# Loading the small vectors as rows and turning them once, in a one-core diffusion trunk layer

## The chip, the cores and the metric

The kernel runs on one core of one Trainium2 chip. Its time is device time in microseconds (us) of one execution of the program; times of several executions are given by their median. One more execution was recorded by the hardware profiler, and all rows below come from it.

## The reference, cut to what matters

The program is one inference step of one trunk layer: token mixing by softmax attention and gated linear attention side by side, then 16 experts that choose their tokens. It has 256 context tokens and 1024 latent tokens with D = 1024, in float32. What the change touches is the opening, where two conditioning vectors are turned into six modulation vectors each, and where small gain vectors are read.

```python
mod_ctx = jax.nn.silu(c_ctx)[None, :] @ w_mod[l] + b_mod[l]      # w_mod (1024, 6144), b_mod (6144,)
mod_lat = jax.nn.silu(c) @ w_mod[l] + b_mod[l]
sh_m, sc_m, gt_m, sh_f, sc_f, gt_f = jnp.split(mod[:, None, :], 6, axis=-1)
h = rms_norm(x, g_pre_mix) * (1.0 + sc_m) + sh_m                 # then proj = h @ w_in
q_a = rms_norm(q_a.reshape(B, T, N_HEADS, HEAD_DIM), g_q)        # and k_a with g_k
x = x + gt_m * rms_norm(mix, g_post_mix)
h = rms_norm(x, g_pre_ffn) * (1.0 + sc_f) + sh_f                 # then the experts
```

g_gla scales the output of the gated linear attention. c_ctx, c, g_pre_mix, g_post_mix and g_pre_ffn are 1024 long, g_gla 256, g_q and g_k 128.

## The kernel before, in words

Each engine has its own program, and they meet on semaphores. Stages follow one another; the opening is built by `sp_front` (SyncE's queue of loads), `pe_front` (TensorE), `act_front` (ScalarE), `dve_front` (VectorE) and `pool_front` (GpSimd). A vector of 1024 is kept "as columns": element k*128 + p lies in partition p at column k, so that it can be a per-partition scale or bias of turned activations.

**The small vectors.** ScalarE's queue first loads the 128x128 identity, then c_ctx and c straight into columns (`cT`, L427, 1024 elements of four bytes each), then b_mod twice, into partition 0 and 1 of `brow` (L429). ScalarE waits for the two conditioning vectors, applies Silu (L431) and copies the result to `cS4` (L433). TensorE waits for the identity and both b_mod rows (`bias_landed`), turns `brow` in forty pieces of 128 columns (L336) into PSUM, and VectorE keeps these 80 columns as `bcol` (L546). g_pre_mix, g_q and g_k (the latter two as rows broadcast to all partitions) are on SyncE's queue at L298, between unit 3's weights and the k/v projection's weights; g_post_mix, g_pre_ffn and g_gla come later on that queue (L313), among the rope tables, the cached keys and values, the router's weights and others.

**The modulation units.** The modulation's weights come in units of 512 columns, 2 MB each (L210). Units 0 to 3 (shift and scale of the token mixing) are computed before any projection, the other six between projections. For one unit, TensorE runs 16 products of 128x512 into PSUM bank 2 (`unit`, L348), ScalarE copies the bank to SBUF (`keep_part`, L445), and eight matmuls, two instructions for each of four, give the unit's columns (`columns`, L357). A unit's product waits for ScalarE's copy of the one before. Units 0 and 1 use weight slots 0 and 1, and units 2 and 3 two slots of their own; their loads wait until unit 0's weights have landed. ScalarE's release of slot 0, right after its copy of unit 0, is what SyncE waits for before the k/v projection's weights.

**The tokens.** GpSimd loads three tiles of 128 tokens (L515) after unit 0's weights have landed, and tiles 3 and 4 after it has computed the reciprocal root of the first three. ScalarE's loop is, for unit u below 3, first `square_x(u)` (L439, the sum of squares of token tile u) and then `keep_part(u)`:

```python
for u in range(PRE):
    if u < 3:
        square_x(u)
    keep_part(u)
```

VectorE scales the tile (L552), TensorE turns it (L367), and ScalarE and VectorE apply scale and shift as they keep it (L456, L568). VectorE first adds `bcol` to the columns of units 0 to 3 (L560) and multiplies by g_pre_mix (L586); ahead of these it waits for `consts_landed`. Then come 30 projections of a token tile by 512 columns (L228), 16 matmuls each: ten of k/v, twenty of q. Between them the heads are normed with g_q or g_k (L613) and turned (L387).

Of the kernel before, what the change touches and what calls it, by code (L numbers as in the profile page):

```python
# [17 lines left out]
ACT = mybir.ActivationFunctionType  # L18
# [58 lines left out]
def build_program(nc, x_prompt, x_sample, cache_k, cache_v, state_gla_fwd, state_gla_bwd, c, c_ctx,  # L77
# [5 lines left out]
    with ctx:  # L83
# [153 lines left out]

        cT = work(16, at=0).rearrange("p (k j) -> p k j", j=2)
        brow = R1[0:2, 0:5 * D]
        x_t = [work(D, at=64)] + [work(D) for _ in range(2)]  # L240
# [19 lines left out]
        INTO_Q = PRE + 3  # L260
        N_CONST, N_CACHE = 3 * 16, 12 * 16
        late = dict(zip((3, 5, 7, 13, 17, 21), range(PRE, NU)))
# [24 lines left out]
        def sp_front(sp):  # L287
            for u in range(PRE):
                load_unit(sp, u)
                if u == 1:  # L290

                    sp.wait_ge(w_full[slot[0]], w_ready[0])
            for dst, src in (
                (gv[:, 0, :], g_pre_mix[0].rearrange("(k p) -> p k", p=P)),
                (gqk[:, 0, :], g_q[0:1, :].broadcast_to([P, HD])),
                (gqk[:, 1, :], g_k[0:1, :].broadcast_to([P, HD])),
            ):
                sp.dma_start(dst, src, allow_slow_non_contiguous=True).then_inc(S("consts_landed"), 16)  # L298
            load_unit(sp, kv_u)
            n = 0  # L300
            for dst, src in (
                (cos_t, k_rope[0].rearrange("(t p) f -> p t f", p=P)),
                (sin_t, k_rope[1].rearrange("(t p) f -> p t f", p=P)),
                *((ck[:, g, :, :], cache_k[0, 0, g].rearrange("(b p) d -> p b d", p=P)) for g in range(HKV)),
                *((vv[:, 0:4, g * HD:(g + 1) * HD], cache_v[0, 0, g].rearrange("(b p) d -> p b d", p=P)) for g in range(HKV)),
                (gv[:, 1, :], g_post_mix[0].rearrange("(k p) -> p k", p=P)),
                (gv[:, 2, :], g_pre_ffn[0].rearrange("(k p) -> p k", p=P)),
                (keep[:, :], k_keep),
                (ggT[:, :], g_gla[0].rearrange("(k p) -> p k", p=P)),
                (w_lr[:, :, :], win[:, C_LR:C_LR + 2 * RANK].rearrange("(k p) n -> p k n", p=P)),  # L310
                (wr[:, 0:KD * NE].rearrange("p (k n) -> p k n", k=KD), w_router[0].rearrange("(k p) n -> p k n", p=P)),
            ):
                sp.dma_start(dst, src, allow_slow_non_contiguous=True).then_inc(S("cache_landed"), 16)  # L313
                n += 16
# [18 lines left out]
        def pe_front(pe):  # L333
            pe.wait_ge(S("bias_landed"), 48)
            for n in range(40):
                m = pe.transpose(ps[:, 3 * BANK + 2 * n:3 * BANK + 2 * n + 2], brow[:, n * P:(n + 1) * P], ident[0:2, 0:2])  # L336
            m.then_inc(S("mod_columns"), 1)
            pe.wait_ge(S("cond_ready"), 2)
# [13 lines left out]
            def columns(u):  # L352
                pe.wait_ge(S("mod_row_kept"), u + 1)
                pe.wait_ge(S("mod_columns_kept"), 1 if u < PRE else u - 1)
                for n in range(4):
                    o = 3 * BANK + 80 + 8 * u + 2 * n
                    m = pe.matmul(ps[:, o:o + 2], part(u)[:, n * P:(n + 1) * P], sel, start=True, stop=True)  # L357
# [66 lines left out]
        def act_front(act, ch):  # L424
            act.dma_start(ident[:, :], k_ident).then_inc(S("bias_landed"), 16)
            for dst, src in ((cT[:, :, 0], c_ctx.rearrange("(k p) -> p k", p=P)), (cT[:, :, 1], c[0].rearrange("(k p) -> p k", p=P))):
                act.dma_start(dst, src, allow_slow_non_contiguous=True).then_inc(S("cond_landed"), 16)  # L427
            for r in range(2):
                act.dma_start(brow[r:r + 1, :], b_mod[0:1, 0:5 * D]).then_inc(S("bias_landed"), 16)  # L429
            act.wait_ge(S("cond_landed"), 32)  # L430
            ch(act.activation(cS[:, :, :], cT, ACT.Silu))  # L431
            act.wait_ge(S("cond_ready"), 1)
# [108 lines left out]
        def dve_front(dve, ch):  # L541
            ch(dve.memset(varq, 1.0))
            dve.wait_ge(S("bias_landed"), 48)
            ch(dve.tensor_reduce(sel, ident[:, :].rearrange("p (c m) -> p m c", c=4)[:, 0:2, :], AX, ALU.add))
            dve.wait_ge(S("mod_columns"), 1)
            dve.tensor_copy(bcol, ps[:, 3 * BANK:3 * BANK + 80].rearrange("p (n j) -> p n j", j=2)).then_inc(S("mod_columns_kept"), 1)  # L546

# [9 lines left out]
            def columns(lo, hi):  # L557
                dve.wait_ge(S("mod_columns"), hi + 1)
                o = 3 * BANK + 80
                ch(dve.tensor_tensor(modT[:, 4 * lo:4 * hi, :], ps[:, o + 8 * lo:o + 8 * hi].rearrange("p (a b) -> p a b", b=2), bcol[:, 4 * lo:4 * hi, :], ALU.add))  # L560
# [21 lines left out]
            scale_x(1)  # L582
            dve.wait_ge(S("consts_landed"), N_CONST)
            columns(0, PRE)

            ch(dve.scalar_tensor_tensor(A1[:, :, :], modT[:, 8:16, :], 1.0, g(0), ALU.add, ALU.mult))  # L586
            dve.sem_inc(S("mod_columns_kept"), 1)
            keep_x(0)
            for n, (u, t) in enumerate(qkv_steps):
# [1480 lines left out]
        pick = WK[0:2, 8 * D + BLK:8 * D + BLK + 2 * P].rearrange("p (j n) -> p j n", j=2)  # L2070
        ROWS_LANDED = 48 + 4 * 16

# [629 lines left out]
```

## Time and profile before

| | us |
|---|---|
| three timed runs, median (lowest to highest) | 2744.28 (2743.43 to 2747.47) |
| profiled execution, its own time | 2748.2 |
| span of its instructions | 2746.3 |
| TensorE busy | 2598.4 (95%) |
| VectorE busy | 1616.3 (59%) |
| ScalarE busy | 1229.2 (45%) |
| GpSimd busy | 236.4 (9%) |

The span runs from the first instruction to the last; all starts below are counted from its begin. PE is TensorE's matmuls, PEld its weight loads, DVE VectorE, ACT ScalarE, POOL GpSimd and SP SyncE; a q behind the name (ACTq) means its queue of DMA issues. A piece of the chain that names a DMA is the time in which the chain waited for that load. Mean granted TensorE clock over the span: 0.978 of full speed.

### The profile page before, as it was taken

The page shows a single profiled execution, that of the slowest core. Times are in us where ns is not written, and L with a number is a line of the kernel's source. Part 1 is how long each engine was busy: PE and PEld are TensorE (multiplying, and loading weights), DVE is VectorE, ACT ScalarE, POOL GpSimd, SP SyncE. Part 2 cuts the span into 40 slices and gives each one's busy share as a digit, 9 for nine tenths or more (in the row PEclk, how much of TensorE's full clock was granted, in tenths as well). Part 3 has the DMA queues.
Part 4 walks back from the last instruction along what each step waited for, and adds up shares of the span by engine and source line. Part 5 has one row for each costly group of instructions (what it writes and reads, how often), then busy time and mean ns, then how long its engine had stood idle before and what let it go on. Part 6 is the DMA issues. An engine that isn't in the chain of part 4 may idle for free.

```text
span 2746.3 us, 36001 instructions
## 1 busy us (share of the span) xinstructions
PE 2598.4 (95%) x14310; PEld 1921.1 (70%) x14310; DVE 1616.3 (59%) x2489; ACT 1229.2 (45%) x1950; POOL 236.4 (9%) x257
## 2 busy tenths in 40 slices
PE   5999799999999999999999999997799999999993
PEld 3444488888788767575767888884577777777772
DVE  1655666666433355757566344556676777777774
ACT  2411354454433233534343332342576767666663
POOL 1211100000000000000001000000010101111012
PEclk9999899999999999999999999998899999999997
DMA  9311000000100300101011300434688898989876
GB/s 295 127 63 60 1 1 0 0 0 0 62 31 16 129 16 1 54 1 54 1 39 51 107 31 31 169 115 172 238 291 310 280 323 281 313 284 313 287 265 209
DMA packets 181911, 344.75 MB, mean 126 GB/s; under 512 B 14744, under 2 KB 42904, under 8 KB 181758
## 3 DMA queue, kind: packets, MB, share of 16 engines
q1 hardware_dynamic: 170060, 314.23, 32.3%
q0 software_dynamic: 9472, 28.32, 4.0%
q8 instruction: 104, 1.70, 0.3%
q10 hardware_dynamic: 2228, 0.11, 0.1%
q14 instruction: 47, 0.39, 0.0%
HBM read 304.37 MB, written 38.27 MB: 125 GB/s over the span
## 4 chain that ended last, share of the span: by engine, by line
PE 66%; issue 22%; DMA 7%; DVE 2%; ACT 1%; POOL 0%; POOLq 0%; ACTq 0%; SPq 0%; DVEq 0%
PE ps L906 16%; PE ps L228 8%; DMA ffn_scratch<-WK 6%; PE ps L1260 6%; PE ps L741 6%; PE ps L1212 5%; PE ps L701 5%; PE ps L1807 4%; PE ps L726 3%; PE ps L1323 2%; PE ps L1306 1%; PE ps L1226 1%; PE ps L2350 1%; PE ps L348 1%; PE ps L1283 1%
## 5 line engine op out<-in xcount | busy, mean ns | idle before, releaser
L2429 ACT ACTIVATE RWr<-R 128x1024 fp32r<-128x1024 f32 x384 | 377.7, 1054 | 72.1 <-PE ps L2350 69.4
L2524 DVE TENSOR_TENSOR W_low<-R,RWr 128x1024 fp32r<-128x1024 f32 x256 | 301.6, 1221 | 84.4 <-ACT RWr L2429 82.4
L2350 PE MATMUL ps<-RWr,R1r 128*128 128x512 f32 x1024 | 329.6, 396 | 6.0 <-DVE R1r L2512 4.3
L906 PE MATMUL ps<-W_high,tile_high 128*128 128x512 f32 x640 | 250.9, 392 | 7.7 <-DVE W_low L984 7.2
L906 PE MATMUL ps<-W_high,tile_low 128*128 128x512 f32 x640 | 250.2, 391 | 0.0
L906 PE MATMUL ps<-W_low,tile_high 128*128 128x512 f32 x640 | 250.2, 391 | 0.0
L228 PE MATMUL ps<-RW,R 128*128 128x512 f32 (+1 forms) x640 | 247.3, 539 | 0.0
L2350 PEld LDWEIGHTS ps<-RWr,R1r 128*128 128x128 f32 x1024 | 192.9, 188 | 58.3 <-issue 14.2
L976 DVE TENSOR_TENSOR tile_low<-R,tile_high 128x1024 fp32r<-128x1024 f32 x80 | 97.9, 1224 | 162.2 <-ACT tile_high L932 162.0
L228 PEld LDWEIGHTS ps<-RW,R 128*128 128x128 f32 x640 | 118.5, 190 | 104.4 <-issue 100.4
L2524 DVE TENSOR_TENSOR tile_high<-R,RWr 128x1024 fp32r<-128x1024 f32 x128 | 150.9, 1221 | 29.9 <-ACT RWr L2429 29.6
L2350 PE MATMUL ps<-RWr,R3r 128*128 128x512 f32 x512 | 166.7, 397 | 0.0
L766 DVE TENSOR_REDUCE st<-ps 128x1 f32<-128x1536 f32 (+1 forms) x80 | 119.2, 1490 | 69.9 <-PE ps L701 69.7
L1260 PE MATMUL ps<-R3r 128*128 128x512 f32 x480 | 157.5, 399 | 2.7 <-issue 2.7
L2350 PE MATMUL ps<-W_low,R1r 128*128 128x512 f32 x384 | 150.4, 392 | 0.0
L932 ACT ACTIVATE tile_high<-R 128x1024 fp32r<-128x1024 f32 x80 | 84.5, 1056 | 143.2 <-PE ps L906 142.8
L701 PE MATMUL ps<-R3r,W_high 128*128 128x512 f32 (+1 forms) x416 | 139.7, 417 | 5.1 <-DVE RW L784 1.7
L906 PEld LDWEIGHTS ps<-W_high,tile_high 128*128 128x128 f32 x640 | 120.7, 189 | 33.5 <-issue 7.8
L1212 PE MATMUL ps<-R,RW 128*128 128x512 f32 (+1 forms) x384 | 140.5, 521 | 0.0
L906 PEld LDWEIGHTS ps<-W_low,tile_high 128*128 128x128 f32 x640 | 121.0, 189 | 25.4
L906 PEld LDWEIGHTS ps<-W_high,tile_low 128*128 128x128 f32 x640 | 120.9, 189 | 25.4
L2369 PE MATMUL ps<-R 128*32 128x256 f32 x2048 | 119.0, 385 | 1.5 <-POOLq L223 1.5
(320 smaller groups left out, 4580.7 us busy)
## 6 DMA issues: line engine op xcount, KB each, us to landing
R<-in_w_dram SPq DMA_DIRECT2D x96, 2048.0 KB, 13.4
RW<-in_w_in_dram SPq DMA_DIRECT2D x11, 1024.0 KB, 5.5
R<-in_w_mod_dram SPq DMA_DIRECT2D x5, 2048.0 KB, 12.8
RW<-in_w_in_dram SPq DMA_DIRECT2D x5, 2048.0 KB, 7.9
RW<-in_w_mod_dram SPq DMA_DIRECT2D x4, 2048.0 KB, 11.5
WK<-in_w_mod_dram SPq DMA_DIRECT2D x3, 2048.0 KB, 8.1
mix_scratch<-R SPq DMA_DIRECT2D x10, 512.0 KB, 2.6
R<-mix_scratch SPq DMA_DIRECT2D x10, 512.0 KB, 6.7
```

Of the source, the lines that this page charges most:

```text
L228: m = pe.matmul(out, lhs(k), Wslot[slot][:, k, off:off + width], start=(k == 0), stop=(k == KD - 1))
L701: m = pe.matmul(ps[:, sset(k) + c0:sset(k) + c0 + w], qst[g][a][:, j * P:(j + 1) * P], kT[b][:, g, k0 + c0:k0 + c0 + w], start=(n == 0), s ...
L741: m = pe.matmul(bank(6 + q % 2, 2 * P), vv[:, v0 + b, g * HD:(g + 1) * HD], pT[q % 2][:, b, :], start=(b == 0), stop=(b == nk - 1))
L766: ch(dve.tensor_reduce(mxa[:, b:b + 1], ps[:, sset(k):sset(k) + tile_plan(T)[0] * P], AX, ALU.max))
L906: i = pe.matmul(bank(m % 4), Tsplit[a][:, m % 2, k, :], Wsplit[b][:, k, :], start=(k == 0 and n == 0), stop=(k == KD - 1 and n == 2))
L1212: m = pe.matmul(bank((2 if n == 1 else 0) + a, w), Wslot[gla_u % 2][:, k, a * DK:(a + 1) * DK], hT[:, k, c0:c0 + w], start=(k == 0), stop= ...
L1260: m = pe.matmul(bank(2 + n % 2), half[a][s][:, k % 4, :], w[b][:, k, :], start=(k == 0 and z == 0), stop=(k == KD - 1 and z == 2))
L1807: m = pe.matmul(bank(b), x[i][:, k, :], w[j][:, k, :], start=(k == 0 and n == 0), stop=(k == KD - 1 and n == 2))
L2350: m = pe.matmul(bank(bank_of(e, i, j)), stat[a][:, k, :], w[b][:, k % 2, :], start=(k == 0 and z == 0), stop=(k == KD - 1 and z == 2))
L2369: m = pe.matmul(ps[c_ * CAP_CTX:(c_ + 1) * CAP_CTX, 4 * BANK + cols:4 * BANK + cols + CQ], x, pair_raw[i][c_ // 2][:, k, (c_ % 2) * CQ:(c_ ...
L2429: act.activation(ring_high[n % RING], pair_raw[i][j][:, 2 * q:2 * q + 2, :], ACT.Copy).then_inc(S("weights_high"), 1)
L2524: dve.tensor_tensor(ring_low[n % RING], pair_raw[i][j][:, 2 * q:2 * q + 2, :], ring_high[n % RING].bitcast(F32), ALU.subtract).then_inc(S( ...
```

## The change

All 1024-long vectors, b_mod's first 5120 elements and g_gla are loaded as rows of 128 elements, one under the other, into 82 partitions of `vrows`, by seven loads on ScalarE's queue: 8 rows of c_ctx, 8 of c, 40 of b_mod, 8 each of the three gains, 2 of g_gla. TensorE turns the whole 82x128 once into PSUM (`vcols`). ScalarE reads the first 16 columns for Silu; VectorE, after ScalarE is done, copies the gains' columns to `gv` and `ggT` and b_mod's columns, each twice, to `bcol`. The two broadcasts of g_q and g_k move from SyncE's queue to ScalarE's, behind the seven loads and ahead of Silu. VectorE's wait for them moves behind the sum of units 0 to 3 and the product with g_pre_mix. The units' columns in PSUM bank 3 start at 96 in place of 80.

```diff
--- before.py
+++ after.py
@@ -235,8 +235,9 @@
 
 
 
-        cT = work(16, at=0).rearrange("p (k j) -> p k j", j=2)
-        brow = R1[0:2, 0:5 * D]
+        used[0] = 16
+        NV = 2 * KD + 40 + 3 * KD + 2
+        vrows, vcols = R1[0:NV, 0:P], ps[:, 3 * BANK:3 * BANK + NV]
         x_t = [work(D, at=64)] + [work(D) for _ in range(2)]
         xn_t = [work(D) for _ in range(2)]
         sq_t = work(D)
@@ -258,7 +259,7 @@
         NU = 5 * D // BLK
         PRE = 2 * D // BLK
         INTO_Q = PRE + 3
-        N_CONST, N_CACHE = 3 * 16, 12 * 16
+        N_CONST, N_CACHE = 2 * 16, 9 * 16
         late = dict(zip((3, 5, 7, 13, 17, 21), range(PRE, NU)))
 
         wk_ = R3[:, 2 * HKV * (N_PAST + N_LAT + N_CTX):]
@@ -290,12 +291,6 @@
                 if u == 1:
 
                     sp.wait_ge(w_full[slot[0]], w_ready[0])
-            for dst, src in (
-                (gv[:, 0, :], g_pre_mix[0].rearrange("(k p) -> p k", p=P)),
-                (gqk[:, 0, :], g_q[0:1, :].broadcast_to([P, HD])),
-                (gqk[:, 1, :], g_k[0:1, :].broadcast_to([P, HD])),
-            ):
-                sp.dma_start(dst, src, allow_slow_non_contiguous=True).then_inc(S("consts_landed"), 16)
             load_unit(sp, kv_u)
             n = 0
             for dst, src in (
@@ -303,10 +298,7 @@
                 (sin_t, k_rope[1].rearrange("(t p) f -> p t f", p=P)),
                 *((ck[:, g, :, :], cache_k[0, 0, g].rearrange("(b p) d -> p b d", p=P)) for g in range(HKV)),
                 *((vv[:, 0:4, g * HD:(g + 1) * HD], cache_v[0, 0, g].rearrange("(b p) d -> p b d", p=P)) for g in range(HKV)),
-                (gv[:, 1, :], g_post_mix[0].rearrange("(k p) -> p k", p=P)),
-                (gv[:, 2, :], g_pre_ffn[0].rearrange("(k p) -> p k", p=P)),
                 (keep[:, :], k_keep),
-                (ggT[:, :], g_gla[0].rearrange("(k p) -> p k", p=P)),
                 (w_lr[:, :, :], win[:, C_LR:C_LR + 2 * RANK].rearrange("(k p) n -> p k n", p=P)),
                 (wr[:, 0:KD * NE].rearrange("p (k n) -> p k n", k=KD), w_router[0].rearrange("(k p) n -> p k n", p=P)),
             ):
@@ -331,10 +323,8 @@
                 load_unit(sp, u)
 
         def pe_front(pe):
-            pe.wait_ge(S("bias_landed"), 48)
-            for n in range(40):
-                m = pe.transpose(ps[:, 3 * BANK + 2 * n:3 * BANK + 2 * n + 2], brow[:, n * P:(n + 1) * P], ident[0:2, 0:2])
-            m.then_inc(S("mod_columns"), 1)
+            pe.wait_ge(S("bias_landed"), 16 * 8)
+            pe.transpose(vcols, vrows, ident[0:NV, 0:NV]).then_inc(S("mod_columns"), 1)
             pe.wait_ge(S("cond_ready"), 2)
 
             def unit(u):
@@ -353,7 +343,7 @@
                 pe.wait_ge(S("mod_row_kept"), u + 1)
                 pe.wait_ge(S("mod_columns_kept"), 1 if u < PRE else u - 1)
                 for n in range(4):
-                    o = 3 * BANK + 80 + 8 * u + 2 * n
+                    o = 3 * BANK + 96 + 8 * u + 2 * n
                     m = pe.matmul(ps[:, o:o + 2], part(u)[:, n * P:(n + 1) * P], sel, start=True, stop=True)
                 m.then_inc(S("mod_columns"), 1)
 
@@ -423,12 +413,14 @@
 
         def act_front(act, ch):
             act.dma_start(ident[:, :], k_ident).then_inc(S("bias_landed"), 16)
-            for dst, src in ((cT[:, :, 0], c_ctx.rearrange("(k p) -> p k", p=P)), (cT[:, :, 1], c[0].rearrange("(k p) -> p k", p=P))):
-                act.dma_start(dst, src, allow_slow_non_contiguous=True).then_inc(S("cond_landed"), 16)
-            for r in range(2):
-                act.dma_start(brow[r:r + 1, :], b_mod[0:1, 0:5 * D]).then_inc(S("bias_landed"), 16)
-            act.wait_ge(S("cond_landed"), 32)
-            ch(act.activation(cS[:, :, :], cT, ACT.Silu))
+            r0 = 0
+            for src, n in ((c_ctx, KD), (c[0], KD), (b_mod[0, 0:5 * D], 40), (g_pre_mix[0], KD), (g_post_mix[0], KD), (g_pre_ffn[0], KD), (g_gla[0], 2)):
+                act.dma_start(vrows[r0:r0 + n, :], src.rearrange("(k p) -> k p", p=P)).then_inc(S("bias_landed"), 16)
+                r0 += n
+            for n, src in enumerate((g_q, g_k)):
+                act.dma_start(gqk[:, n, :], src[0:1, :].broadcast_to([P, HD])).then_inc(S("consts_landed"), 16)
+            act.wait_ge(S("mod_columns"), 1)
+            ch(act.activation(cS[:, :, :].rearrange("p k j -> p j k"), vcols[:, 0:2 * KD].rearrange("p (j k) -> p j k", j=2), ACT.Silu))
             act.wait_ge(S("cond_ready"), 1)
             act.activation(cS4[:, :, 0:2], cS[:, :, :], ACT.Copy).then_inc(S("cond_ready"), 1)
 
@@ -540,10 +532,13 @@
 
         def dve_front(dve, ch):
             ch(dve.memset(varq, 1.0))
-            dve.wait_ge(S("bias_landed"), 48)
+            dve.wait_ge(S("bias_landed"), 16 * 8)
             ch(dve.tensor_reduce(sel, ident[:, :].rearrange("p (c m) -> p m c", c=4)[:, 0:2, :], AX, ALU.add))
             dve.wait_ge(S("mod_columns"), 1)
-            dve.tensor_copy(bcol, ps[:, 3 * BANK:3 * BANK + 80].rearrange("p (n j) -> p n j", j=2)).then_inc(S("mod_columns_kept"), 1)
+            dve.wait_ge(S("cond_ready"), 2)
+            ch(dve.tensor_copy(gv[:, :, :].rearrange("p n k -> p (n k)"), vcols[:, 56:80]))
+            ch(dve.tensor_copy(ggT[:, :], vcols[:, 80:82]))
+            dve.tensor_copy(bcol, vcols[:, 2 * KD:2 * KD + 40].unsqueeze(2).broadcast_to([P, 40, 2])).then_inc(S("mod_columns_kept"), 1)
 
             def scale_x(t):
                 dve.wait_ge(S("x_rstd"), t + 1)
@@ -556,7 +551,7 @@
 
             def columns(lo, hi):
                 dve.wait_ge(S("mod_columns"), hi + 1)
-                o = 3 * BANK + 80
+                o = 3 * BANK + 96
                 ch(dve.tensor_tensor(modT[:, 4 * lo:4 * hi, :], ps[:, o + 8 * lo:o + 8 * hi].rearrange("p (a b) -> p a b", b=2), bcol[:, 4 * lo:4 * hi, :], ALU.add))
                 dve.sem_inc(S("mod_columns_kept"), 1)
 
@@ -580,11 +575,11 @@
 
             scale_x(0)
             scale_x(1)
-            dve.wait_ge(S("consts_landed"), N_CONST)
             columns(0, PRE)
 
             ch(dve.scalar_tensor_tensor(A1[:, :, :], modT[:, 8:16, :], 1.0, g(0), ALU.add, ALU.mult))
             dve.sem_inc(S("mod_columns_kept"), 1)
+            dve.wait_ge(S("consts_landed"), N_CONST)
             keep_x(0)
             for n, (u, t) in enumerate(qkv_steps):
                 if n + 1 < NT:
@@ -2068,7 +2063,7 @@
 
         row_b, row_g = R3[0:2, 9 * D:10 * D], WK[0:2, 9 * D:10 * D]
         pick = WK[0:2, 8 * D + BLK:8 * D + BLK + 2 * P].rearrange("p (j n) -> p j n", j=2)
-        ROWS_LANDED = 48 + 4 * 16
+        ROWS_LANDED = 16 * 8 + 4 * 16
 
         def dve_topk(dve, ch):
             begin(dve, "dve", 8)
```

## Rows read from the trace of the kernel before

**Rows 1.** The page's busy tenths in 40 equal slices of the span, TensorE's row.
```profile
PE   5999799999999999999999999997799999999993
```

**Rows 2.** Chain that ended last, 0 to 120 us: start us, length us, what.
```profile
...
8.44 15.35 DMA R<-in_b_mod_dram
...
23.83 4.42 PE ps L336 x40
28.26 3.62 PE ps L348 x16
...
31.89 0.60 ACT R L445
...
40.57 3.32 PE ps L348 x16
...
44.56 1.05 PE ps L357 x8
45.61 1.90 PE ps L348 x16
...
53.29 6.87 PE ps L228 x16
...
```

**Rows 3.** Timeline: start us, length us, engine, line, operation, count.
```profile
...
0.73 0.45 ACTq L425 DMA_DIRECT2D ident<-in_k_ident_dram  x1
...
1.85 0.76 ACTq L427 DMA_DIRECT2D WK<-in_c_dram  x1
...
9.25 2.44 SPq L210 DMA_DIRECT2D R<-in_w_mod_dram  x2
9.91 1.32 POOL L515 DMA_DIRECT2D WK<-in_x_prompt_dram  x2 [8.58 <-DMA RW<-in_w_mod_dram]
...
11.73 10.69 SPq L298 DMA_DIRECT2D gv<-in_g_pre_mix_dram  x1
...
22.94 1.04 ACT L439 ACTIVATE WK<-WK 128x1024 f32<-128x1024 f32 x1
...
23.89 0.19 ACT L439 ACTIVATION_READ_ACCUMULATOR WK<-WK 128x1 f32 x1
...
31.94 0.38 SPq L210 DMA_DIRECT2D RW<-in_w_in_dram  x1
...
40.54 1.15 POOL L515 DMA_DIRECT2D WK<-in_x_sample_dram  x2
...
```

**Rows 4.** DMA issues, 0 to 60 us: count, KB each, us from issue to landing.
```profile
...
w_lr<-in_w_in_dram SPq DMA_DIRECT2D x1, 128.0 KB, 2.9
...
gqk<-in_g_q_dram SPq DMA_DIRECT2D x1, 64.0 KB, 8.5
...
WK<-in_c_dram ACTq DMA_DIRECT2D x1, 4.0 KB, 20.7
...
```

**Rows 5.** The same of narrow windows: units 0, 2, 3, token tile 0, k/v weights.
```profile
RW<-in_w_mod_dram SPq DMA_DIRECT2D x1, 2048.0 KB, 8.5
...
R<-in_w_mod_dram SPq DMA_DIRECT2D x1, 2048.0 KB, 16.7
...
R<-in_w_mod_dram SPq DMA_DIRECT2D x1, 2048.0 KB, 21.7
WK<-in_x_prompt_dram POOLq DMA_DIRECT2D x1, 512.0 KB, 7.2
...
RW<-in_w_in_dram SPq DMA_DIRECT2D x1, 2048.0 KB, 7.9
```

**Rows 6.** Stretches: busy us (count) of five engines, granted clock, DMA share, GB/s.
```profile
8.00:14.00 6.00, 0.00 (x0) 0.00 (x0) 0.00 (x0) 1.28 (x1) 1.84 (x3) 1.00 1.10 348
...
21.00:29.00 8.00, 5.17 (x44) 4.54 (x48) 0.80 (x3) 1.47 (x4) 0.76 (x2) 1.00 1.06 385
...
```

**Rows 7.** TensorE alone, 299.4 to 316.4 us: the stretch, and its turns' idle time.
```profile
299.40:316.40 17.00, 8.72 (x31) 0.50 0.00 1
...
L387 PE MATMUL ps<-ident,R 128*128 128x128 f32 x4 | 1.1, 434 | 4.5 <-DVE R L631 4.5
...
```

## The prediction

> **What bounds the kernel now.** I read the page's slices first: TensorE is at nine tenths or more nearly everywhere and only half busy in the first slice, 0 to 69 us [rows 1]. So the change, which touches only the opening, is worth what it takes out of that slice, if the rest is a chain that follows it. Next comes the chain that ended last, cut to the opening. The reader sees a wait of 15.35 us on the loads of b_mod to 23.79, then forty small turns in 4.42 us, then four rounds of product, ScalarE eviction and eight column products (units 0 to 3), then the first projection at 53.29; from there on the pieces are TensorE's, one behind the other [rows 2]. Nothing in the opening hangs on an absolute time except what was issued at the start; if the rounds begin earlier, the projections do, and the shift reaches the end. The timeline says who issues what and when, and the landings say how long each load took [rows 3 to 5].
>
> Why b_mod is late: it is on ScalarE's queue behind c_ctx and c, 2048 four-byte pieces. c needed 20.7 us to land [rows 4]; the b_mod rows follow it in the same queue. All this time the weights moved beside it.
>
> **Part 1: vectors as rows.** Removed from ScalarE's queue: two loads of 1024 four-byte pieces and two b_mod loads. Added: seven loads of 8, 8, 40, 8, 8, 8 and 2 rows of 512 bytes, then two broadcasts. An issue took 0.45 us for the identity's 128 rows and 0.76 us for c [rows 3]. I take 0.45 with 0.03 between (these loads have fewer rows than the identity): from 1.2, the seventh is issued at about 4.6 and the broadcasts at 5.6. Small loads landed 2.9 us after their issue (w_lr) and 8.5 us in the worst case (g_q, behind weights in SP's own queue) [rows 4]. So all eight have landed at about 7.1; with 0.76 a load and 8.5, at 15.2. Zero is no possible lower end, as issue alone takes to 4.6. The one turn is at least a fortieth of the 4.42 us, 0.1; Silu and copy fit between c's landing (1.85 + 20.7 = 22.55) and square_x(0) at 22.94, so 0.4 [rows 3, 4]; with two hand-overs I take 0.9 us in all: ready at 8.0, or 16.1 at worst.
>
> The Trainium skill, "DMA: Bandwidth & Descriptors", section "Anatomy of one DMA", counts a fixed cost of some 2.0 us for each DMA, which speaks against replacing four loads by nine. An estimate from it with the seven paid one after another would put the last at 1.2 + 7 x 2.0 = 15.2, and overlapped at about 7. The trace leans to overlap; what the serial case would do with this trace's own prices is a rival below.
>
> **Part 2: the forty turns.** 4.42 us of the chain [rows 2] become one turn. This is part of the shift below and not an addition to it.
>
> **Part 3: what is late next.** Unit 0's weights were issued at 0.73 and landed 8.5 us later, at 9.2 [rows 3, 5]. So TensorE's first product starts at 9.2 in place of 28.26 and ends 3.6 us later, at 12.9. But ScalarE runs square_x(0) ahead of keep_part(0), in program order. Square needs token tile 0, which GpSimd issues at 9.91, after unit 0's weights, and which took 7.2 us: landed at 17.1 [rows 3, 5]. Before, it hid under the wait for c (square ran at 22.94). Now it is the gate. Queued behind it on ScalarE are keep_part(0), so the eight column products, unit 1's product (one PSUM bank for all rows), the release of weight slot 0 and with it the load of w_k/w_v. Square takes 1.04 us and its accumulator read 0.19 [rows 3], so keep_part(0) starts at 18.3 where it started at 31.89 [rows 2]. **The shift is 31.89 - 18.3 = 13.6 us.** The vectors, ready at 8.0, do not matter in this; at their worst, 16.1, the product would end at 19.7 and the shift be 12.2. The transfers' other bound: x tile 0 can land sooner only by the share of the four-byte pieces; in the 21 to 29 stretch, without ScalarE's pieces, 385 GB/s moved, against 348 in 8 to 14 with them [rows 6]. Ten per cent of the 7.2 is 0.7 us; I take 0 and keep 14.3 as that end.
>
> **Part 4: does the rest follow by 13.6?** The loads are not all moved, so each date must be checked. Unit 2's weights landed at 9.25 + 16.7 = 26.0 and are now wanted at 40.57 - 13.6 = 27.0. Unit 3's: issued at about 9.7, 21.7 us, landed at 31.4; wanted at 45.61 - 13.6 = 32.0 [rows 2, 3, 5]. The four-byte pieces gone, both should be about 1 us sooner: before, they cost a tenth of the rate from about 5 to 21. The k/v weights: their issue (31.94, just after keep_part(0)) moves to 18.4 and lies behind unit 3 in SP's queue. They took 7.9 us [rows 5]; now they come behind unit 3 (30.4), and token tiles 3 and 4 (GpSimd, 40.54 before, now 27.0 [rows 3]) share the engines: 2.1 + 1.05 MB at 385 GB/s are 8.2 us, 38.6. Wanted at 53.29 - 13.6 = 39.7. All three hold, each by about a microsecond, and that is the cap too: if TensorE were quicker, the weights would bind at a shift of some 14.5. If unit 3 and k/v come without the 1 us, the loss is at most about 1 us.
>
> **Part 5: edits at nothing.** SP loses g_pre_mix, whose issue alone took 10.69 us [rows 3], g_q, g_k, and later three more columns. SP had nothing urgent until keep_part(0), so this gives nothing on the chain by itself; in the new order it clears SP by about 12, before 18.4, without which k/v's load would be issued at 28 or later and be late. So this cover is needed. VectorE gets two more small copies and a wait for cond_ready; behind them stand the bcol copy and scale_x(0), wanted at 14.4 and 18.5, ready near 10. The wait for the broadcasts moves behind columns(0, 4); they land by 10. Cache, rope and router loads end earlier by less than 13.6, but are wanted only by the third token tile, 16 us after the first projection.
>
> **Sum.** Profiled execution: 2748.2 - 13.6 = 2734.6 (span 2746.3 - 13.6 = 2732.7). The median of the timed runs, 2744.28, is 3.9 below the profiled one; from it I predict **2730.7**.
>
> **Rivals.**
> **A, the clock rises later.** Unit 0's 16 products took 3.62 us, unit 2's 3.32 and unit 3's 1.90 [rows 2]: TensorE was at its lower level, 1.2 GHz, up to the end of unit 2 and at 2.4 from there, after 19 us of nearly unbroken work from 23.83. Low costs nine tenths more. Now a gap of over 5 us lies between unit 0 and its columns (12.9 to 18.4). If the clock is still low in unit 3 and its columns, and in unit 2's columns, that costs 1.7 + 2 x 0.9 (nine tenths of 1.05) = 3.5 us: shift 10.1, 2734.2. If still low through the first projection, 6.87 us there grow by 6.2: shift 3.9, 2740.4. Between them lies the bulk of this case. For it: at 299.4 to 316.4 the granted clock is 0.50, with 4.5 us of idle time ahead of turns in it [rows 7]. Against: from 18.4 the new order has the same density as the old one had from 28.2, which was enough within 15 us.
> The Trainium skill, "TensorE: Matmul & The Clock Gate", "HAM oscillation", says idle gaps between bursts put the clock back to half, and in Part 4 that transposes do not count as busy. By this, unit 0's early product earns nothing and removing the turns loses nothing.
> **B, the slower one.** The same place, carried on: low through the first two projections costs 3.5 + 2 x 6.2 = 15.9 us, 2.3 us slower than before, 2746.6. It takes the sign only if the clock is still low well into the second projection, at about 66 us (the first starts at 39.7 + 3.5 and takes 13.1), over 40 us into steady work; no row shows such a delay.
> **C, the transfers bind.** Weights or tile 0 land 1 to 3 us later than worked out, the rate falling under nine small loads, three token tiles and weights together: shift 10.6 to 12.6, 2731.7 to 2733.7. For: the margins are thin. Against: less is moved in small pieces than before.
> **D, the small loads are serial.** 2.9 us each one after another: 1.2 + 8 x 2.9 = 24.4 with the identity, first product at 25.3, shift 28.3 - 25.3 = 3.0 us: 2741.3, within the noise. This is also the case in which the change doesn't do what it says. Against: SP went on issuing behind each load, and w_lr took 2.9 us with router rows and weights issued right behind it.
>
> **How the numbers follow.** Forecast 0.62, with its own range 2728 to 2733 (shift 11.5 to 14.5, and 1.5 us for medians that moved from 2743.4 to 2747.5 in three runs); A 0.13, B 0.03, C 0.17, D 0.05. Two tenths of a per cent, 5.5 us, is what a measurement can tell from no change. Faster by more: the forecast, C and, of A, the part with shift above 5.5 (0.10): 0.89. Within: the rest of A (0.03) and D: 0.08. Slower: B, 0.03. For 8 in 10 the range runs from 2727 (shift 15 and a lucky median) to 2738 (most of A, all of C).
>
> **What would show it.** Right: first product at about 9; ScalarE idle up to the landing of token tile 0, square_x(0) at about 17, keep_part(0) at 18.3; k/v's issue at 18.4; first projection at 39 to 40; later stages equally long. Wrong: the vectors' turn later than 15 (Part 1); a wait ahead of units 1 to 3 or the first projection named by a weight load (Part 4); 1060 ns products in unit 3 (A); tile 0 landing away from 17. The whole is wrong if a later stage takes the 13.6 us back.

## The result

The changed kernel takes 2738.5 us (median of 20 runs, 2735.1 to 2747.6) where the kernel before takes 2745.5 (20 runs, 2742.7 to 2751.3). The ratio is 0.9975, with a 95% interval of 0.9968 to 0.9981: 7.0 us faster, between 5.2 and 8.8. The forecast was 13.6 us and 2730.7; the measured median lies half a microsecond beyond the range's upper end, and the gain is half of the forecast. The profiled execution took 2737.9 us (span 2736.1), 10.3 below the profiled one of before. That the medians differ by 7.0 and this pair by 10.3 is itself part of the answer.

The chain of the changed kernel's opening (start us, length us, what), to be held against [rows 2]:

```profile
...
9.99 7.54 DMA WK<-in_x_prompt_dram
...
18.70 0.49 ACT R L437
...
21.10 3.61 PE ps L338 x16
...
27.25 3.61 PE ps L338 x16
...
31.54 1.87 PE ps L347 x8
33.41 3.50 PE ps L338 x16
...
41.63 1.94 PE ps L357 x8
43.57 8.56 PE ps L228 x16
...
```

The wait for b_mod and the forty turns are gone. In their place stand unit 0's weights (landed at 9.30) and then token tile 0, and ScalarE's copy of unit 0 (L437 here, L445 before) starts at 18.70 where it started at 31.89. That is 13.2 us. But the first projection (L228) starts at 43.57 where it started at 53.29, and ends at 52.13 where it ended at 60.16: 9.7 and 8.0 us. So 5.2 us were lost between ScalarE's copy and the end of the first projection. Item by item against before: unit 2's products 3.61 for 3.32, its columns (L347) 1.87 for 1.05, unit 3's products 3.50 for 1.90, the second turn of tokens (L357) 1.94 for 1.06, the projection 8.56 for 6.87. Not one of these is a wait for a load; each is the same work taking longer.

Where the clock stood in the changed kernel, TensorE alone (stretch, its length, busy us with instructions, granted clock, DMA share, GB/s):

```profile
12.71:16.12 3.41, 0.37 (x4) 1.00 1.05 399
16.12:36.60 20.48, 15.94 (x72) 0.50 1.04 393
36.60:40.02 3.42, 2.24 (x20) 1.00 1.08 254
40.02:46.84 6.82, 5.21 (x13) 0.50 0.96 224
...
```

The transfers came as dated. Landings in the changed kernel, from narrow windows of the DMA issues as in [rows 5] (units 2 and 3, token tile 0, k/v's weights; KB, us to landing):

```profile
R<-in_w_mod_dram SPq DMA_DIRECT2D x1, 2048.0 KB, 15.8
...
R<-in_w_mod_dram SPq DMA_DIRECT2D x1, 2048.0 KB, 20.8
WK<-in_x_prompt_dram POOLq DMA_DIRECT2D x1, 512.0 KB, 7.5
...
RW<-in_w_in_dram SPq DMA_DIRECT2D x1, 2048.0 KB, 21.9
```

Issued at 9.32, about 9.7, 9.99 and 17.60, they landed at 25.1, 30.5, 17.5 and 39.5. The prediction had 25, 30.4, 17.1 and 38.6.

### The profile page after: what moved, and what is told of

The parts are those of the page before. It is cut to its first block, busy times and chain, and to the rows that moved or that the text cites. A ratio compares the mean times of both kernels' runs of the same rounds, so it can differ in the third digit from the quotient of the medians.

```text
span 2736.1 us, 35924 instructions
## 1 busy us (share of the span) xinstructions
PE 2598.0 (95%) x14271; PEld 1918.6 (70%) x14271; DVE 1616.8 (59%) x2491; ACT 1229.0 (45%) x1950; POOL 236.8 (9%) x257
## 3 DMA queue, kind: packets, MB, share of 16 engines
q1 hardware_dynamic: 166380, 314.09, 32.2%
## 4 chain that ended last, share of the span: by engine, by line
PE 66%; issue 22%; DMA 8%; DVE 2%; ACT 1%; POOL 0%; POOLq 0%; SPq 0%; DVEq 0%; ACTq 0%
PE ps L901 16%; PE ps L228 8%; DMA ffn_scratch<-WK 6%; PE ps L1255 6%; PE ps L736 6%; PE ps L1207 5%; PE ps L696 5%; PE ps L1802 4%; PE ps L721 3%; PE ps L1318 2%; PE ps L1301 1%; PE ps L1221 1%; PE ps L2345 1%; PE ps L338 1%; PE ps L1278 1%
## 5 line engine op out<-in xcount | busy, mean ns | idle before, releaser
L228 PE MATMUL ps<-RW,R 128*128 128x512 f32 (+1 forms) x640 | 249.0, 542 | 0.0
L228 PEld LDWEIGHTS ps<-RW,R 128*128 128x128 f32 x640 | 119.2, 191 | 105.5 <-issue 101.5
## 6 DMA issues: line engine op xcount, KB each, us to landing
R<-in_w_dram SPq DMA_DIRECT2D x96, 2048.0 KB, 13.2
```

The costliest lines, as they stand in the source:

```text
L228: m = pe.matmul(out, lhs(k), Wslot[slot][:, k, off:off + width], start=(k == 0), stop=(k == KD - 1))
```

## Seven profiles side by side

One profile of each kernel could not say whether the clock's course is a property of the kernel or of the execution. So each was profiled again. The second profile of the changed kernel and that of before come from a chip each; the third and fourth of before and the third of the changed kernel come from one chip, again another.

**Before, three times more.**

> The kernel before, profiled once more. If the earlier profile of before was a favourable draw of the clock, the first projection's end lies away from 60.2 us, or the granted clock falls ahead of the first projection, as it did at 40.0 in the changed kernel and at 35.7, 39.1 and 41.4 in three others. If the clock behaves worse in the changed kernel only, this one again stays at the upper level from about 43 through the first projection, ending at 60.2.

> The kernel before, a third profile. Theory: the moment at which the clock rises is a matter of the execution, and the two profiles of before (43.4 and 43.6, at 2748.2 and 2748.4 us) are late draws, 3 to 4 us above the medians of 2744 to 2745.5; a third has it elsewhere, between 32 and 44, with the first projection's end between 55 and 60.3. Rival: before always has it at 43.5, and its timed runs are shorter for another reason; end at 60.2 again.

> The kernel before, a fourth profile, with the same expectations as the third: an end of the first projection between 55 and 60.3 by the theory, 60.2 by the rival.

**Changed, twice more.**

> The changed kernel, profiled once more. Clock theory: where the granted clock rises in the opening differs between executions. Unit 0 again starts near 9.7 and keep_part(0) near 18.7, but the first projection starts anywhere between 38 and 43.6 and takes 6.9 to 13 us, as the clock stands. Rival (transfers): the first projection starts at 43 to 44 again, waiting for k/v's weights, whatever the clock.

> The changed kernel, a third profile. Theory: the first projection ends anywhere between 48 (second profile) and 54.4 (unit 0 to 3 all at the lower level), and the clock falls once more ahead of it unless it rose only shortly before. Rival: 52.1 or 48.0 again.

What came out, in us. "Rest" is the execution's own time less the first projection's end.

| kernel | copy of unit 0 | unit 3's products, length | first projection, start and length | its end | time | rest |
|---|---|---|---|---|---|---|
| before | 31.89 | 1.90 | 53.29, 6.87 | 60.16 | 2748.20 | 2688.0 |
| before, 2nd | 31.88 | 1.90 | 53.40, 6.87 | 60.27 | 2748.42 | 2688.2 |
| before, 3rd | 31.71 | 1.90 | 48.35, 8.57 | 56.91 | 2743.05 | 2686.1 |
| before, 4th | 32.50 | 1.90 | 51.31, 8.56 | 59.88 | 2746.42 | 2686.5 |
| changed | 18.70 | 3.50 | 43.57, 8.56 | 52.13 | 2737.89 | 2685.8 |
| changed, 2nd | 18.98 | 1.97 | 39.44, 8.61 | 48.05 | 2737.01 | 2689.0 |
| changed, 3rd | 17.58 | 3.68 | 42.68, 8.95 | 51.63 | 2738.87 | 2687.2 |

The third profile of before, its chain:

```profile
28.31 3.38 PE ps L348 x16
...
33.41 1.90 PE ps L348 x16
...
37.04 1.90 PE ps L348 x16
...
40.66 1.90 PE ps L348 x16
...
48.35 8.57 PE ps L228 x16
```

and its granted clock in the same columns as above:

```profile
31.25:48.32 17.07, 12.12 (x101) 1.00 0.96 278
48.32:51.73 3.41, 3.41 (x6) 0.50 0.67 84
```

Here the clock rose at 31.25 in place of 43.39, units 1 to 3 took 1.90 us each, and the first projection began 4.9 us sooner. The second profile of before had repeated the first (43.6, end at 60.27), as the reading "the clock behaves worse in the changed kernel only" asked; only the third and the fourth (37.7) decided. They lie on one chip and differ by 6.5 us in the rise, so the rise is a matter of the execution, and the rival (always 43.5) falls. Both early profiles of before were late draws.

The means of four and of three say three things. ScalarE's copy of unit 0 moves from 32.0 to 18.4: 13.6 us, the forecast shift. The stretch from there to the first projection's end grows from 27.3 to 32.2: 4.9 us lost, and the two groups do not overlap (25.2 to 28.4 before, 29.1 to 34.1 changed). The rest is 2687.2 against 2687.3; as it scatters by some 2 us before and 3 us changed, this shows that no later stage takes back more than a microsecond or two. The end of the first projection comes 8.7 us sooner and the time of these executions 8.6. That is 1.6 more than the 7.0 of the medians over 20 runs each: so few profiles hit the mean of the timed runs no better, and this part of the missing gain is not attributed to a stage.

The second profile of the changed kernel shows the limit on the other side. There the clock rose at about 25, unit 3's products waited for their weights (30.81), and the first projection stood at 39.44, k/v's landing date; then it ran for 8.61, because the clock had fallen ahead of it. So its rival, a start at 43 to 44 whatever the clock, falls. My expectation for the third changed profile asked for an end between 48 and 54.4, and it was 51.6; the rival's 52.1 is near, but the course was another one:

```profile
22.84:29.66 6.82, 4.48 (x36) 1.00 1.05 386
29.66:46.73 17.07, 13.30 (x45) 0.50 1.03 304
```

The clock was up by unit 2, whose products took 1.92 us. So TensorE was ready for unit 3 ahead of its weights and waited 1.88 us for them, up to 30.65. In that wait the clock fell, and unit 3's products took 3.68. In two of three profiles of the changed kernel a weight load is thus on the chain, wherever the clock had let TensorE catch up with it.

## Is it the gaps?

**The gap after unit 0 filled.** The edit, in the changed kernel:

```diff
+            def fill(n):
+                for _ in range(n):
+                    pe.matmul(bank(4), ident[:, :], ident[:, :].unsqueeze(1).broadcast_to([P, 4, P]), start=True, stop=True)
             for u in range(PRE):
                 unit(u)
+                fill({0: 12, 3: 0}.get(u, 0))
                 columns(u)
```

> The changed kernel with 12 extra products of 128x512 on the identity, into an unused PSUM bank, between unit 0's products and its columns (the work is added, nothing is left out). Clock theory: the clock stays at the upper level through the gap of 5.7 us, unit 1's products take 1.9 us in place of 3.6, units 2 and 3 then wait for weights (landed at 25.1 and 30.5), the first projection starts at 39.5 (k/v's weights) in place of 43.6 and takes 6.9 in place of 8.6: 4 to 5.8 us faster than the changed kernel (median 2733 to 2734.5). If unit 0 ran at the lower level, the twelve would take 10 us and overrun the gap by 5. Rival, that the missing gain was lost in transfers or later stages: no change, 2738.5, or slower by what overruns.

Measured: 2736.0 us (5 runs, 2733.2 to 2737.4), ratio to before 0.9966 (0.9952 to 0.9979). Its chain:

```profile
9.77 3.64 PE ps L338 x16
13.41 11.39 PE ps L382 x24
24.80 0.79 PE ps L347 x8
25.59 1.90 PE ps L338 x16
...
29.21 1.90 PE ps L338 x16
...
32.84 1.90 PE ps L338 x16
...
41.39 7.47 PE ps L228 x16
```

Each extra product is two instructions, so the twelve took 11.39 us and put unit 0's columns off to 24.80, 5.6 us after the 19.2 of the changed kernel. Nevertheless the first projection ends at 48.86, 3.3 us sooner than at 52.13, as units 1 to 3 take 1.90 us each. So more work on TensorE did not make the opening longer. How much shorter it became, this one profile doesn't settle: the changed kernel's own second profile ended the first projection at 48.05, this profile is of the fastest of the five runs, and the two intervals of the ratio overlap. The size missed too (39.5 was forecast for the start, and 2733 to 2734.5 for the median), by the overrun, which I had reckoned only for the low level, and by a fall of the clock ahead of the first projection (7.47 us for 6.87).

**All gaps filled.** The number of extra products cut to the gaps: 2 ahead of the one turn, 5 after unit 0's products, 1 each after the columns of units 1 and 2, and 2 ahead of the second turn of tokens; the identity gets a semaphore of its own.

```diff
+            pe.wait_ge(S("ident_landed"), 16)
+            fill(2)
...
             pe.transpose(vcols, vrows, ident[0:NV, 0:NV]).then_inc(S("mod_columns"), 1)
...
             for u in range(PRE):
                 unit(u)
+                fill({0: 5}.get(u, 0))
                 columns(u)
+                fill({1: 1, 2: 1}.get(u, 0))
             turn_x(0)
+            fill(2)
```

> The changed kernel with extra 128x512 products on the identity into an unused PSUM bank wherever TensorE waits in the opening: 2 before the one turn, 5 after unit 0's products (12 in the earlier experiment took 11.4 us, 6 too many), 1 after the columns of units 1 and 2, 2 ahead of the second turn of tokens. Clock theory: at the upper level from about 15 on and no fall near 39; keep_part(0) at 18.7, unit 3's products at 30.8, first projection at 39.5 (k/v's weights) for 6.9 us: end at 46.4 in place of 52.1, median 2733. Rival (opening bound by transfers or by something in later stages): the first projection's end comes forward, the median does not, 2736 to 2738.5.

Measured: 2733.2 us (5 runs, 2731.4 to 2738.2), ratio 0.9962 (0.9948 to 0.9976). The chain and the clock of its last stretch:

```profile
17.60 21.89 DMA RW<-in_w_in_dram
...
39.53 7.13 PE ps L228 x16
...
```

```profile
20.39:23.81 3.42, 3.35 (x16) 0.50 1.05 387
23.81:60.00 36.19, 32.98 (x141) 1.00 1.04 342
```

The first projection starts at 39.53, right at k/v's landing, and ends at 46.67, where 46.4 was forecast. The clock does not fall near 40 any more; it did fall once, from 20.39 to 23.81, over unit 1's products (3.52 us), which the expectation did not have. The end lies below all three of the changed kernel's (48.05 to 52.13), 3.9 us ahead of their mean of 50.6. The kernel before, run beside it, stood at 2744.0 (20 runs), so the gain is 10.9 us where the changed kernel's was 7.0: 3.9 more again, by medians 5.3. Most of what the clock had taken comes back, and no later stage absorbs it. The size is that of five runs, with the profiled one the fastest, and the two intervals of the ratio still touch. This is the fastest version that was run. The same lines show the cap that the prediction gave: with the clock up, the weights bind.

**The kernel before, filled.** 19 extra products while TensorE waits for b_mod, and 2 ahead of the second turn of tokens.

> The kernel before with the same kind of extra products: 19 of 128x512 on the identity while TensorE waits for b_mod, and 2 ahead of the second turn of tokens. Clock theory: unit 0's products start at 28.3 as before, but take 1.9 us, and so on to the first projection at 46.5, ended at 53.4 in place of 60.2: against its own profile 6.8 us faster, and 3 to 6 against its median (2739.5 to 2742.5). At the upper level on both sides the change would then be worth 53.4 - 46.7 = 6.7 us, half of the forecast, as the changed kernel is held by k/v's weights at 39.5. Rival (the clock costs the changed kernel alone): no gain here.

Measured: 2745.2 us (12 runs, 2738.3 to 2747.3) against 2745.3, ratio 0.9993 (0.9983 to 1.0004): no gain, and the expectation missed. Its chain and clock say why:

```profile
5.04 19.38 PE ps L336 x38
24.42 2.56 PE ps L342 x40
26.97 2.78 PE ps L354 x16
...
32.29 3.61 PE ps L354 x16
```

```profile
10.72:27.79 17.07, 17.07 (x81) 1.00 1.06 376
27.79:41.44 13.65, 12.24 (x60) 0.50 1.08 301
```

The fill did lift the clock, at 10.72. The forty turns then ran at the upper level, 2.56 us for 4.42, but right behind them, at 27.79, the clock fell, and the rest of unit 0 and units 1 and 2 ran low again, until 41.44. TensorE had been busy without a break. So this run does not compare the two kernels at one clock level, and what the change is worth there stays open. It does show a fall of the clock 0.8 us behind forty turns two columns wide, with no pause to blame. That it was the turns is argued, not shown: no run of this kernel has the fill without them.

## Is tile 0 the gate, and what are the parts worth?

**The forty turns put back** ahead of the one turn, into an unused bank:

```diff
+            for n in range(40):
+                pe.transpose(ps[:, 4 * BANK + 2 * n:4 * BANK + 2 * n + 2], vrows[0:2, :], ident[0:2, 0:2])
             pe.transpose(vcols, vrows, ident[0:NV, 0:NV]).then_inc(S("mod_columns"), 1)
```

> The changed kernel with forty 2x128 turns put back ahead of the one turn, into an unused PSUM bank. Gate theory (token tile 0's landing sets keep_part(0)): the turns delay unit 0's products from 9.7 to about 14, which end at 17.7, still ahead of 18.7: no change in keep_part(0), time within 1.5 us of 2738.5 apart from what the clock does. Rival (each turn removed is worth its time): 4.4 us slower, 2742.9.

Measured: 2739.7 us (8 runs, 2734.5 to 2741.9), ratio to before 0.9972 (0.9961 to 0.9983). Timeline:

```profile
8.80 4.42 PE L328 MATMUL ps<-ident,R 2*128 2x2 f32 x40 [8.80 <-DMA R<-in_g_gla_dram]
...
14.08 3.64 PE L340 MATMUL ps<-RW,WK 128*32 128x512 f32 x16 [0.52 <-ACT WK L427]
```

```profile
18.73 0.58 ACT L439 ACTIVATE R<-ps 128x512 f32<-128x512 f32 x1
```

The same copy in the changed kernel, by the same view:

```profile
18.60 0.58 ACT L437 ACTIVATE R<-ps 128x512 f32<-128x512 f32 x1
```

Unit 0's products start 4.4 us later and ScalarE's copy at 18.73 against 18.60. In the new order the turns cost nothing that can be measured: "turned once" is not where the gain is.

This run also limits the answer on the gaps. With the turns put back, the gap between unit 0's products and its columns is only 1.64 us, and yet its profile has the lowest clock of all: units 0 to 3 at 3.6 us each, the rise at 49.5, the first projection's end at 54.42. From its chain:

```profile
45.50 8.92 PE ps L228 x16
```

So it is not the length of that gap alone. Dense products in the waits went with a higher clock in both profiles that had them; turns two columns wide did not.

**b_mod first, in the kernel before.** Only the order on ScalarE's queue is changed:

```diff
+            for r in range(2):
+                act.dma_start(brow[r:r + 1, :], b_mod[0:1, 0:5 * D]).then_inc(S("bias_landed"), 16)
             for dst, src in ((cT[:, :, 0], c_ctx...), (cT[:, :, 1], c[0]...)):
                 act.dma_start(dst, src, allow_slow_non_contiguous=True).then_inc(S("cond_landed"), 16)
-            for r in range(2):
-                act.dma_start(brow[r:r + 1, :], b_mod[0:1, 0:5 * D]).then_inc(S("bias_landed"), 16)
```

> The kernel before, with one edit: ScalarE issues the two b_mod rows ahead of c_ctx and c, which stay four-byte columns. Queue theory: b_mod lands near 7, the forty turns run from 7 to 12, c still lands at 21 to 22 and becomes the wait, unit 0 starts at 22 to 22.5 in place of 28.2: 6 us faster than before (2739.5) apart from the clock. So most of the change's gain would be had without any row loads. Rival (b_mod is late by itself, not by its place behind the small pieces): no change.

Measured: 2739.6 us (11 runs, 2738.5 to 2742.3), ratio 0.9979 (0.9970 to 0.9988), 5.9 us below the 2745.5 of before.

```profile
2.63 20.81 DMA WK<-in_c_dram
...
23.98 3.68 PE ps L348 x16
...
27.68 0.61 ACT R L445
...
45.20 8.42 PE ps L228 x16
```

b_mod has landed by 7.66, so it was late by its place in the queue. c's columns land at 23.4 and become the wait; the turns have vanished behind it. Unit 0 starts 4.3 us sooner, 1.5 less than forecast. Two swapped issues give a gain that the runs cannot tell from that of the whole change, though its copy of unit 0 stands at 27.7 and not at 18.7. There is no gap after unit 0 here, the clock rose at once (unit 1's products took 1.90), and the 9 us of difference at the copy are down to 1.5 at the first projection's end (53.6 against 52.1; 3.0 against the mean of 50.6).

**ScalarE's copy of unit 0 ahead of its square of tile 0:**

```diff
             for u in range(PRE):
+                if u == 0:
+                    keep_part(u)
                 if u < 3:
                     square_x(u)
-                keep_part(u)
+                if u:
+                    keep_part(u)
```

> The changed kernel with ScalarE's copy of unit 0 put ahead of its square of token tile 0. Gate theory: keep_part(0) starts at 13.2 in place of 18.7, k/v's load is issued 5 us sooner but stays behind unit 3's in the queue; unit 1's products wait for their weights (17.8), the later ones run at 24 to 25 and 31 in place of 27.2 and 33.4; the first projection starts about 2 us sooner than the changed kernel's 43.6, and the median is 2736.5, if the clock behaves alike. Rival (tile 0 is not what sets the opening): no change, 2738.5. Rival (the clock theory's other side: more broken work keeps the clock low longer): no gain or slower although keep_part(0) moves.

Measured: 2741.5 us (11 runs, 2738.8 to 2746.8), ratio to before 0.9992 (0.9983 to 1.0001), against 0.9975 of the changed kernel: by medians 3.0 us slower than it, and 4.5 by what each gained on before as run beside it (2744.0 here). The copy moved as forecast, the rest did not:

```profile
13.52 0.60 ACT L437 ACTIVATE R<-ps 128x512 f32<-128x512 f32 x1 [3.87 <-PE ps L338]
...
16.92 3.64 PE L338 MATMUL ps<-RW,WK 128*32 128x512 f32 x16 [0.89 <-DMA RW<-in_w_mod_dram]
...
25.22 3.64 PE L338 MATMUL ps<-R,WK 128*32 128x512 f32 x16 [1.82 <-DMA R<-in_w_mod_dram]
...
33.21 3.64 PE L338 MATMUL ps<-R,WK 128*32 128x512 f32 x16 [2.57 <-DMA R<-in_w_mod_dram]
```

```profile
32.34:49.41 17.07, 13.41 (x46) 0.50 1.03 301
```

TensorE now waits three times for weights, and unit 3's land at 33.2 in place of 30.5: token tiles 3 and 4, set free 3.3 us sooner (GpSimd at 23.91 against 27.23), went over the same DMA engines while unit 3's weights were still on their way. Between 27.2 and 33.2 GpSimd's queue moved 1.05 MB; at the 391 GB/s of that time these are the 2.7 us. With waits in between, unit 2's products stay at the low level, and the clock is down from 32.34 to 49.41. That is the third answer named in the expectation: the gate opened 5.2 us sooner, and the kernel got slower.

**g_pre_mix as columns and the two broadcasts back on SyncE,** ahead of k/v's weights, as before, with VectorE's wait for them back in its old place:

> The changed kernel with g_pre_mix as four-byte columns and the broadcasts of g_q and g_k back on SyncE's queue ahead of k/v's weights. Theory of the prediction: their issue keeps SyncE until 28 or later, k/v's weights land at 40 to 42 in place of 39.5, and the first projection, at 43.6 because of the clock, hardly waits: 0 to 1 us slower than the changed kernel, 2739. Rival (SyncE's relief is a large part of the gain): 3 us slower or more.

Measured: 2738.0 us (9 runs, 2736.5 to 2739.9), ratio to before 0.9976 (0.9966 to 0.9986): the same as the changed kernel.

```profile
11.25 9.16 SPq L299 DMA_DIRECT2D gv<-in_g_pre_mix_dram  x1
...
26.25 0.43 SPq L210 DMA_DIRECT2D RW<-in_w_in_dram  x1
```

```profile
RW<-in_w_in_dram SPq DMA_DIRECT2D x1, 2048.0 KB, 13.5
```

The issue came at 26.25 in place of 17.60, but the weights landed at 39.8 against 39.5, as either way they lie behind unit 3's in one queue. The first projection, at 41.8 in this profile, did not wait. TensorE's work is that of the changed kernel, and here the clock rose at 35.4 and stayed up (6.87 us for the projection): a fourth course.

## Why the prediction was wrong

**What bounds the opening (right).** The wait for b_mod and its cause, the 2048 small pieces ahead of it, were as told; swapping the issues alone had b_mod landed by 7.66 and moved unit 0 by 4.3 us.

**Part 1 (the mechanism right, the date 1.6 us early).** The eight loads had landed at 8.75 and the vectors were ready at 9.6, against 7.1 and 8.0; as token tile 0 is the gate, this cost nothing. Seven issues took 0.27 to 0.73 us each and their flights overlapped: rival D did not occur. The Trainium skill ("DMA: Bandwidth & Descriptors", "Anatomy of one DMA") gives its fixed cost of about 2.0 us for a DMA on GpSimd's path; the prediction took it over to ScalarE's queue. Eight such costs in a row would be 16 us, an estimate from that figure; all eight loads had landed 8.0 us after the first issue, so it does not add up here.

**Parts 2 and 3 (right).** The turns' 4.42 us vanish inside the shift: putting them back left the copy where it was. Token tile 0 is the gate, 7.5 us of flight for 7.2, and the shift at ScalarE's copy was 13.2 us in the first pair and 13.6 in the mean of all profiles (13.6 was forecast).

**Part 4, "does the rest follow by 13.6?" (the step that failed).** The dates of the loads held within a microsecond; what I took over unchanged was the length of TensorE's own work behind the gate, 28.3 us in the one profile I had. It was 27.3 us in the mean before and 32.2 after. This is rival A. I had its place and its prices (3.5 us, or 9.7 with the first projection all low; measured 4.9 in the mean), but gave it 0.13, when all three profiles of the changed kernel show it in some form. The argument against it, "the new order has the same density as the old one", read one execution as the rule. That execution was a late draw of the clock and so hid what before still had to gain: its third profile is 5.2 us shorter. The margins of about a microsecond on the weights were not kept either: unit 3's were waited for in two of the three changed profiles, by 0.36 and 1.88 us.

A second term was put at nothing: the clock falls again ahead of the first projection or as it starts, in three of three profiles of the changed kernel and two of four of before, and costs 1.7 us and up there (8.56 for 6.87). The prediction let the clock rise once and stay.

The Trainium skill ("TensorE: Matmul & The Clock Gate", "HAM oscillation") says that idle gaps between bursts put the clock back to half. The stretches above agree: 0.37 us of work in 3.41, then 20.48 us at 0.50. It was cited beside the rival and given too little weight.

**Part 5 (half right).** SyncE's relief gives nothing on the chain, but it is not "needed" either: with the old issues the k/v load was issued 8.7 us later and landed at the same time. Being behind unit 3's weights in the queue was the bound, and I had that in Part 4 without using it here.

**The median.** Subtracting from 2744.28 was 1.2 us off at the base (2745.5 over 20 runs). And the profiled execution that supplied every duration was one of the slow draws; only more profiles could show that. Of the 6.6 us between the forecast gain and the measured one, the profiles put 4.9 on TensorE's clock; the other 1.7 lie between few profiles and the medians and stay open.

## What to carry to other kernels

When an edit lets TensorE start earlier but leaves it waiting for the next load, price the work behind the wait at both clock levels, and profile the kernel before several times: one profile shows one course of the clock. Opening a gate does not pay by itself; look at what arrives at the next date, what the earlier release sends over the same DMA engines, and whether the work in between becomes more broken. Where four-byte pieces stand ahead of a wanted load in a queue, try the order of the issues first: here two swapped issues gave 5.9 us where the whole change gave 7.0, which the runs cannot tell apart.

## What was not expected of the hardware

Adding work to an idle TensorE shortened the program: eleven products of 128x512 on the identity, spread over the gaps, took the median from 2738.5 to 2733.2 us (five runs; 3.9 us by what each gained on before). Forty turns two columns wide, 2.56 us of unbroken work, were followed by a fall of the granted clock to 0.50 at 27.79 although TensorE had not paused since 5.04. And the opening of the kernel before varied by 3.4 us between its second and third profile, in which the wait for b_mod ended at 23.77 and 23.84: by nothing but when the clock rose and fell.
